# The sample's two attention items joined into one, and the down matmuls spread over seven items

## Chip, cores and metric

The kernel runs on the eight cores of one Trainium2 chip. Every core takes one prompt sequence of 2048 tokens and four sample streams of 64 tokens through all four layers; the cores exchange nothing, and each reads all the weights from HBM. The metric is the device time of the slowest core in microseconds (us), median of several runs.

## The reference, cut to what matters

```python
def layer(x, mem_k, mem_v, cache_k, cache_v, conv_state, ...):
    u = rms_norm(x, attn_norm_g) @ w_in
    q, k, v, cb, cc, cx, mq = jnp.split(u, SPLIT_IDX, axis=-1)
    ...
    # prompt: chunks of 64, each reads two earlier chunks and itself;
    # sample: 64 new tokens read 128 cached keys and each other
    a = sink_attention(q, k, v, sinks, valid)     # exp(s) / (sum exp(s) + exp(sink))
    cy = cb * causal_conv(cc * cx, conv_state, conv_w)
    mo = memory_attention(mq, mem_k, mem_v)       # 256 memory tokens, plain softmax
    mix = concat[rms_norm(a), rms_norm(cy), rms_norm(mo)]
    h = x + mix @ w_out
    gate, up = jnp.split(rms_norm(h, ffn_norm_g) @ w_gate_up, 2, axis=-1)
    return h + (silu(gate) * up) @ w_down
```

Width 1024, 8 query heads on 2 key heads of 64, 4 memory heads of 64, feed-forward width 2816. The window attention adds the exponential of a learned sink to its denominator; the memory attention adds nothing.

## The kernel before

**Steps.** A core works on groups of T = 576 tokens, 512 of the prompt (`TP`) and 64 of one sample stream. There are four groups and four layers, so 16 steps; `ORDER` interleaves two groups, so that step s and step s - 1 belong to different groups. Within a step TensorE (PE) does the input products, the attention, the output product and the up products (22 tiles of 128 rows, `NJ`). The down product of step s - 1 (`down`, the matmuls of the line `ps[0] <- act, w`) is not done by itself: it is cut up and laid between the attention items of step s, so that PE has work while ScalarE (ACT) and VectorE (DVE) do the softmax. Step 0 has no down product to lay there.

**Attention items.** `ITEMS` lists them. `w0` to `w3` are the four 128-token blocks of the prompt's window attention, `m0` and `m1` the memory attention of the prompt (two heads each), `ws` the window attention of the 64 sample tokens and `ms` their memory attention. For item k PE does `scores(s, k)` into banks 1 and 2 (half of the heads in each, on half of the array's rows), ACT does `exps` into the bf16 tiles `pT` (for `ws` into `pTs`), PE does `values` into bank 3, which yields the raw sums in one half of the partitions and the denominators in the other. For window items DVE adds the sink (`denominators`, den <- ps, esink) and ACT moves the values out (`weigh`, a_f <- ps); for memory items ACT takes the logarithm of the denominators straight from PSUM and DVE moves the values (`lift`, pb <- ps). ACT then has 1/den by Ln and Exp, and DVE multiplies (`divide`). PE runs scores one item ahead of values.

**Down matmuls.** `down` is a generator of 352 matmuls: 16 chains of 22, chain i being output chunk i // 2 and half i % 2 of the tokens. All use PSUM tensor ps0, the even chains one bank of it and the odd chains the other, so chain i cannot start before DVE has added chain i - 2 to the residual (`xadd`, x <- ps, x, 128x288). `FILL` says how many matmuls are laid at each place: entries 0 and 1 ahead of the items, entry 2 + k after the values of item k. What is left follows the last sums. DVE's place for each xadd is worked out from `FILL` in its own `attention`: after the denominators or lift of item k it does the xadds that are due at (done + 14) // 22, after the masks (done + 20) // 22, after the divide (done + 28) // 22, where done is the number of matmuls laid before the values of item k. An engine's instructions run in the order of the program text; they wait on semaphores and nothing passes another.

**Norm of the attention output.** ACT squares a_f (`a0`, `a1`: two squares of 1152 columns), DVE folds each into `sqs`, PE sums over the partitions (`sums`), ACT makes the factor (`rsqrt`), DVE scales into `mx` (`out_scale`), which the output product reads; the same for the memory half (`mem`). In between ACT also squares the residual of the next step (`xsquare`, places in `XSQUARE`), DVE gathers these squares (`xgather`, xa <- xa, 128x1152), and after item 5 (`CONV`) DVE scales the convolution's output (mx <- yb, two instructions). In step 15 there is no next step, so xsquare and xgather fall away.

Of the kernel before, what the change touches and what calls it, by code (L numbers as in the profile page):

```python
# [7 lines left out]
BF16 = mybir.dt.bfloat16  # L8
# [19 lines left out]
ITEMS = ["w0", "m0", "w1", "w2", "w3", "ws", "m1", "ms"]  # L28
# [7 lines left out]
FILL = [16, 12, 28, 28, 28, 28, 28, 28, 48, 56]  # L36
# [83 lines left out]
def build_program():  # L120
# [45 lines left out]
    with ExitStack() as es:  # L166
# [26 lines left out]
        pTs = [sb("pTs%d" % i, [128, 512], BF16) for i in range(2)]  # L193
# [89 lines left out]
        def place_of(k, h=None):  # L283

            item, lo = ITEMS[k], slice(0, 128) if h is None else slice(64 * h, 64 * h + 64)
            if item == "ms":
                return pb[lo, :, TP:T]
            if item[0] == "m":
                return pb[lo, int(item[1]), 0:TP]
            return a_f[lo, :, TP:T] if item == "ws" else a_f[lo, :, 128 * int(item[1]):128 * int(item[1]) + 128]  # L290

        def raw_values(s, k, h):

            item = ITEMS[k]
            n = {"ms": 128, "ws": 256}.get(item, 512)
            v = ps[value_bank(s, k)][64 * h:64 * h + 64, 512 * h:512 * h + n]
            if item == "ms":
                return v.rearrange("p (c t) -> p c t", c=2)
            return v if item[0] == "m" else v.rearrange("p (a t) -> p a t", a=4)
# [16 lines left out]
        def tensor_program(e):  # L316
# [96 lines left out]
            def scores(s, k):  # L413
# [9 lines left out]
                if item[0] == "w" and item != "ws":  # L423
                    p = int(item[1])
                    qc = 128 * p
                    for kd in range(0 if 4 * g + p > 0 else 1, 2):
                        for h in range(2):
                            lo = slice(64 * h, 64 * h + 64)
                            if kd:
                                keys = kh[lo, qc:qc + 128]  # L430
                            elif p:
                                keys = kh[lo, qc - 128:qc]
                            else:
                                keys = kcar[l][lo, :]
                            m = e.matmul(ps[us[h]][:, 512 * kd:512 * kd + 512], keys, uq[lo, 0:4, qc:qc + 128], start=True, stop=True,  # L435
                                         tile_position=(64 * h, 0))
                elif item == "ws":
                    w.wait_ge(*ld_c["kcT"].at(s))
                    for kd in range(2):
                        for h in range(2):  # L440
                            lo = slice(64 * h, 64 * h + 64)
                            keys = kh[lo, 448:576] if kd else kcT[lo, :]
                            m = e.matmul(ps[us[h]][:, 256 * kd:256 * kd + 256], keys, uq[lo, 0:4, TP:T], start=True, stop=True,
                                         tile_position=(64 * h, 0))
                elif item == "ms":
                    w.wait_ge(*v_uq.at(s, "m1"))
                    w.wait_ge(*ld_c["mkcT"].at(s))
                    for c in range(2):
                        for kt in range(2):
                            for h in range(2):  # L450
                                lo = slice(64 * h, 64 * h + 64)
                                m = e.matmul(ps[us[h]][:, 128 * c + 64 * kt:128 * c + 64 * kt + 64], mkcT[lo, c, 128 * kt:128 * kt + 128],
                                             uq[lo, 4 + c, TP:T], start=True, stop=True, tile_position=(64 * h, 0))
# [13 lines left out]
            def values(s, k):  # L467
# [7 lines left out]
                if item == "ws":  # L475
                    w.wait_ge(*ld_c["vc"].at(s))
                    for h in range(2):
                        for kd in range(2):
                            m = e.matmul(ps[u][:, 512 * h:512 * h + 256], vones(4 if kd else 9, h), pTs[h][:, 256 * kd:256 * kd + 256],  # L479
                                         start=kd == 0, stop=kd == 1)  # L480
                        m.then_inc(*mm_pv.mark(s, k, h))
                elif item == "ms":
                    for i in range(4):
                        w.wait_ge(*ld_mvc[i].at(s))
                    for h in range(2):
                        for c in range(2):
                            for kt in range(2):
                                m = e.matmul(ps[u][:, 512 * h + 64 * c:512 * h + 64 * c + 64], vones(26 + 2 * kt + c, h),
                                             pp[h][:, 0, 128 * c + 64 * kt:128 * c + 64 * kt + 64], start=kt == 0, stop=kt == 1)
                        m.then_inc(*mm_pv.mark(s, k, h))  # L490
# [17 lines left out]
                free[u] = [a_dln.at(s, k), v_lift.at(s, k)] if item[0] == "m" else [v_den.at(s, k), a_lift.at(s, k)]  # L508
# [21 lines left out]
            def attention(s):  # L530
# [17 lines left out]
                for k in range(NI):  # L548
# [115 lines left out]
        def scalar_program(e):  # L664
# [93 lines left out]
            def exps(s, k):  # L758
# [3 lines left out]
                for h in range(2):  # L762
                    u, p = 1 + h, pT[2 * (k % 2) + h]
                    if item == "ws":
                        e.activation(out=pTs[h][:, 0:256], in_=ps[u][:, 0:256], func=AF.Exp, scale=0.125)
                        m = e.activation(out=pTs[h][64:128, 256:512], in_=ps[u][64:128, 256:512], func=AF.Exp, scale=0.125)
                    else:
                        if k > 1:
                            w.wait_ge(*mm_pv.at(s, k - 2, h))
                        if item == "ms":  # L770
                            m = e.activation(out=p[:, 0, 0:256], in_=ps[u][:, 0:256], func=AF.Exp, scale=0.125)
                        else:
                            k0 = 1 if k == 0 and g == 0 else 0
                            m = e.activation(out=p[:, k0:2, :], in_=u2(u, 512)[:, k0:2, :], func=AF.Exp, scale=0.125)  # L774
                    m.then_inc(*a_exp.mark(s, k, h))

            def weigh(s, k):

                item = ITEMS[k]
                n = {"ms": 128, "ws": 256}.get(item, 512)  # L780
# [45 lines left out]
            def attention(s):  # L826
# [10 lines left out]
                for k in range(NI):  # L837
# [92 lines left out]
        def vector_program(e):  # L930
# [184 lines left out]
            def denominators(s, k):  # L1115

                l = ORDER[s][1]
                n = 256 if ITEMS[k] == "ws" else 512
# [4 lines left out]
                for h in range(2):  # L1123
# [13 lines left out]
            def divide(s, k):  # L1137

                item = ITEMS[k]
                n = {"ms": 128, "ws": 256}.get(item, 512)  # L1140
                o, d = place_of(k), den[k % 2][:, 0:n]
                if item == "ms":
                    d = d.rearrange("p (c t) -> p c t", c=2)
                elif item[0] == "w":
                    d = d.rearrange("p (a t) -> p a t", a=4)
                if item[0] == "m":
                    w.wait_ge(*v_lift.at(s, k))
                w.wait_ge(*a_den.at(s, k))
                e.tensor_tensor(out=o, in0=o, in1=d, op=ALU.mult).then_inc(*v_at.mark(s, k))  # L1149
# [17 lines left out]
            def attention(s):  # L1167
# [13 lines left out]
                for k in range(NI):  # L1181
                    done = sum(FILL[:2 + k])
                    if ITEMS[k][0] == "w":
                        denominators(s, k)
                    else:
# [19 lines left out]
                out_scale(s, "a", 0, 2)  # L1205
# [4 lines left out]
                out_scale(s, "a", 2, 4)  # L1210
# [422 lines left out]
```

## Time and profile before

| | |
|---|---|
| three runs | 3088.12, 3087.96 and 3627.21 us; median 3088.12 |
| profiled execution, slowest core | span 3100.5 us (cores from 3083.9 to 3100.5) |
| PE | busy 3041.9 us, 98% of the span, 24610 matmuls |
| PE weight loads | 2323.4 us, 75% |
| DVE | 1485.1 us, 48% |
| ACT | 1393.6 us, 45% |
| GpSimd (issues the weight DMAs) | 496.1 us, 16% |

The execution that was profiled has its span and no other time of its own; the three runs were made without the profiler. A busy engine is one with an instruction in work; matmuls overlap, so PE's busy time is near the span whenever it never waits. A time after a row's name is in us unless it is marked ns.

### The profile page before, as it was taken

The page shows a single profiled execution, that of the slowest core. Times are in us where ns is not written, and L with a number is a line of the kernel's source. Part 1 is how long each engine was busy: PE and PEld are TensorE (multiplying, and loading weights), DVE is VectorE, ACT ScalarE, POOL GpSimd, SP SyncE. Part 2 cuts the span into 40 slices and gives each one's busy share as a digit, 9 for nine tenths or more (in the row PEclk, how much of TensorE's full clock was granted, in tenths as well). Part 3 has the DMA queues.
Part 4 walks back from the last instruction along what each step waited for, and adds up shares of the span by engine and source line. Part 5 has one row for each costly group of instructions (what it writes and reads, how often), then busy time and mean ns, then how long its engine had stood idle before and what let it go on. Part 6 is the DMA issues. An engine that isn't in the chain of part 4 may idle for free.

```text
span 3100.5 us, 65038 instructions; the slowest of 8 cores (3083.9 to 3100.5 us)
## 1 busy us (share of the span) xinstructions
PE 3041.9 (98%) x24610; PEld 2323.4 (75%) x24610; DVE 1485.1 (48%) x2573; ACT 1393.6 (45%) x2087; POOL 496.1 (16%) x908
## 2 busy tenths in 40 slices
PE   6799999999999999999999999999999999999999
PEld 4477777777777777777777777777777777777777
DVE  4635536265362744626355362553626446263431
ACT  5626436164551645426364362644516354362520
POOL 1111212111121211212111121111112112121111
PEclk9799999999999999999999999999999999999999
DMA  9497979879698796979979798796988969789786
GB/s 197 72 135 106 159 110 142 129 115 158 105 141 123 121 156 99 148 129 170 164 130 161 115 139 129 117 134 108 142 124 123 141 101 149 113 133 139 125 139 116
DMA packets 163309, 407.57 MB, mean 131 GB/s; under 512 B 48192, under 2 KB 56768, under 8 KB 163008
## 3 DMA queue, kind: packets, MB, share of 16 engines
q0 software_dynamic: 142464, 378.59, 81.1%
q1 hardware_dynamic: 20544, 24.82, 2.8%
q8 instruction: 207, 3.39, 0.4%
q14 instruction: 94, 0.77, 0.1%
HBM read 768.73 MB, written 14.20 MB: 253 GB/s over the span
## 4 chain that ended last, share of the span: by engine, by line
PE 97%; ACT 1%; DVE 1%; issue 1%; DMA 0%; SPq 0%; ACTq 0%; DVEq 0%
PE ps L337 66%; PE ps L522 22%; PE ps L506 2%; PE ps L347 2%; PE ps L378 1%; PE ps L435 1%; PE ps L496 1%; PE ps L461 1%; PE ps L479 0%; DMA x<-xT 0%; PE ps L402 0%; PE ps L395 0%; ACT pT L774 0%; DVE mx L935 0%; DVE xa L935 0%
## 5 line engine op out<-in xcount | busy, mean ns | idle before, releaser
L337 PE MATMUL ps<-mx,w 128*128 128x288 bf16 x13312 | 1658.4, 288 | 7.1 <-DVE mx L935 3.8
L337 PEld LDWEIGHTS ps<-mx,w 128*128 128x128 bf16 x13312 | 1307.2, 98 | 351.9 <-issue 15.3
L1334 DVE TENSOR_TENSOR act<-ps,rs 128x576 bf16<-128x576 f32 x352 | 266.6, 758 | 979.7 <-PE ps L337 954.0
L522 PE MATMUL ps<-act,w 128*128 128x288 bf16 x5632 | 719.3, 286 | 0.0
L881 ACT ACTIVATE rs<-ps 128x576 f32<-128x576 f32 x352 | 229.2, 651 | 1077.0 <-PE ps L337 1076.8
L522 PEld LDWEIGHTS ps<-act,w 128*128 128x128 bf16 x5632 | 549.2, 98 | 161.0 <-issue 6.5
L1386 POOL DMA_DIRECT2D w<-WA x536 | 285.5, 534 | 1730.6 <-PE ps L337 1353.8
L337 PE MATMUL ps<-xa,w 128*128 128x288 bf16 x3328 | 432.2, 288 | 1.0 <-DVE xa L935 1.0
L337 PEld LDWEIGHTS ps<-xa,w 128*128 128x128 bf16 x3328 | 326.3, 98 | 88.9 <-issue 2.6
L1386 POOL DMA_DIRECT2D w<-WD x256 | 135.3, 528 | 849.8 <-PE ps L337 433.8
L774 ACT ACTIVATE pT<-ps 128x1024 bf16<-128x1024 f32 (+1 forms) x192 | 182.4, 1002 | 34.3 <-PE ps L435 31.4
L681 ACT ACTIVATE rs<-ps 128x576 f32<-128x576 f32 x191 | 123.4, 646 | 134.4 <-PE ps L347 133.9
L1165 DVE TENSOR_TENSOR x<-ps,x 128x288 f32<-128x288 f32 x256 | 116.3, 455 | 120.8 <-PE ps L522 117.4
L692 ACT ACTIVATE uq<-ps 128x576 bf16<-128x576 f32 x128 | 82.5, 644 | 152.5 <-PE ps L337 152.5
L683 ACT ACTIVATE rs<-rs 128x576 f32<-128x576 f32 x191 | 130.5, 683 | 17.7
L935 DVE SCALAR_TENSOR_TENSOR uq<-uq,gtab_sb,rs 128x576 bf16<-128x576 bf16 x96 | 78.4, 817 | 108.1 <-ACT rs L683 108.0
L1264 DVE TENSOR_TENSOR x<-ps,x 128x576 f32<-128x576 f32 x120 | 90.1, 753 | 63.8 <-PE ps L337 63.0
L1125 DVE TENSOR_TENSOR den<-ps,esink 64x512 f32<-64x512 f32 (+1 forms) x160 | 101.6, 635 | 36.6 <-PE ps L506 33.1
L1149 DVE TENSOR_TENSOR a_f<-a_f,den 128x512 f32<-128x512 f32 (+1 forms) x80 | 51.1, 639 | 107.2 <-ACT den L798 107.2
L935 DVE SCALAR_TENSOR_TENSOR mx<-x,gtab_sb,rs 128x576 bf16<-128x576 f32 (+1 forms) x136 | 98.4, 776 | 6.0 <-ACT rs L899 5.6
L935 DVE SCALAR_TENSOR_TENSOR xa<-x,gtab_sb,rs 128x576 bf16<-128x576 f32 x128 | 98.1, 808 | 2.5 <-ACT rs L683 2.5
L792 ACT ACTIVATE a_f<-ps 64x512 f32<-64x512 f32 (+1 forms) x160 | 87.3, 546 | 1.3
(131 smaller groups left out, 1796.2 us busy)
## 6 DMA issues: line engine op xcount, KB each, us to landing
w<-WA POOLq DMA_DIRECT2D x536, 512.0 KB, 7.8
w<-WD POOLq DMA_DIRECT2D x256, 352.0 KB, 4.8
x<-xT SPq DMA_DIRECT2D x16, 576.0 KB, 9.3
yT<-x SPq DMA_DIRECT2D x15, 576.0 KB, 7.7
mkcTs<-mkcT POOLq DMA_DIRECT2D x16, 128.0 KB, 9.7
vall<-mvc POOLq DMA_DIRECT2D x64, 32.0 KB, 8.9
x<-memT SPq DMA_DIRECT2D x4, 256.0 KB, 10.2
o_mk<-den SPq DMA_DIRECT2D x8, 128.0 KB, 9.5
```

What stands on the lines that cost most here:

```text
L337: m = e.matmul(ps[u][:, 512 * b:512 * b + H], wv[:, kc, co:co + 128], src[:, kc, H * si:H * si + H], start=kc == 0, stop=kc == 7)
L522: m = e.matmul(ps[0][:, 512 * si:512 * si + H], wv[:, k % 11, :], act[:, k, H * si:H * si + H], start=k == 0, stop=k == NJ - 1)
L681: e.activation(out=halves(r[:]), in_=u2(u), func=AF.Ln, bias=EPS).then_inc(*a_ln.mark(*key))
L683: e.activation(out=r[:], in_=r[:], func=AF.Exp, scale=-0.5).then_inc(*a_rs.mark(*key))
L774: m = e.activation(out=p[:, k0:2, :], in_=u2(u, 512)[:, k0:2, :], func=AF.Exp, scale=0.125)
L881: e.activation(out=halves(r[:]), in_=u2(UPS[j % 2][0]), func=AF.Silu).then_inc(*a_silu.mark(s, j))
L935: e.scalar_tensor_tensor(out=out, in0=in_, scalar=col, in1=r, op0=ALU.mult, op1=ALU.mult).then_inc(sem, by)
L1125: m = e.tensor_tensor(out=den[k % 2][64 * h:64 * h + 64, 0:n].rearrange("p (a q) -> p a q", a=4), in0=ps[value_bank(s, k)][64 - 64 * h:128 ...
L1165: e.tensor_tensor(out=o, in0=ps[0][:, 512 * si:512 * si + H], in1=o, op=ALU.add).then_inc(*v_x.mark("dn", s, c, si))
L1264: e.tensor_tensor(out=o, in0=u2(TURN[c % 4]), in1=o, op=ALU.add).then_inc(*v_x.mark("out", s, c))
L1334: e.tensor_tensor(out=halves(act[:, j, :]), in0=u2(UPS[j % 2][1]), in1=halves(rs[rs_slot.get((s, "silu", j), 0)][:]), op=ALU.mult).then_in ...
L1386: e.dma_start(out=wb[n % NW][:, 0:src.shape[-1]], in_=src).then_inc(*ld_w[n % NW].mark(n))
```

## The change

The items `ws` and `ms` become one item `s` at position 5, followed by `m1`, so there are seven items. Its scores and values are the same matmuls as those of `ws` and `ms` (four window matmuls of 256 columns and eight memory matmuls of 64 for each), but the scores go into one pair of banks: window scores against the cached keys in columns 0 to 255, memory scores in 256 to 511, window scores against the new keys in 512 to 767. One exponential of 512 columns takes the first two, and one of 256 the third. The values of `s` lie side by side in bank 3, 256 window and 128 memory columns. DVE adds the sink to the window denominators and copies the memory denominators beside them, so that one Ln and one Exp of 384 columns serve both. ACT moves the window values, DVE the memory values, after ACT. `FILL` is new. The sums of `a` move behind the last item, the factor of `a` behind the square of `mem`, and the scaling of `a` is done in one piece. `XADD`, `XSQUARE` and `CONV` stay. The diff below shows, in this order, the tables, PE's `values` and `attention`, ACT's `exps` and `attention`, and DVE's `denominators`, `lift`, `divide` and `attention`.

```diff
-ITEMS = ["w0", "m0", "w1", "w2", "w3", "ws", "m1", "ms"]
+ITEMS = ["w0", "m0", "w1", "w2", "w3", "s", "m1"]
-FILL = [16, 12, 28, 28, 28, 28, 28, 28, 48, 56]
+FILL = [16, 12, 31, 31, 31, 31, 31, 46, 28, 44]
...
-                free[u] = [a_dln.at(s, k), v_lift.at(s, k)] if item[0] == "m" else [v_den.at(s, k), a_lift.at(s, k)]
+                free[u] = {"m": [a_dln.at(s, k), v_lift.at(s, k)], "w": [v_den.at(s, k), a_lift.at(s, k)],
+                           "s": [v_lift.at(s, k), a_lift.at(s, k)]}[item[0]]
...
                     fill(FILL[2 + k])
-                    if k == NI - 2:
-                        bank(1)
-                        w.wait_ge(*v_sqs.at(s, "a0"))
-                        sums(1, ones512, sqs[1], *mm_ns.mark(s, "a0"), last=False)
-                        w.wait_ge(*v_sqs.at(s, "a1"))
-                        sums(1, ones512, sqs[0], *mm_ns.mark(s, "a1"), first=False)
-                        free[1] = a_ln.at(s, "a")
+                bank(1)
+                w.wait_ge(*v_sqs.at(s, "a0"))
+                sums(1, ones512, sqs[1], *mm_ns.mark(s, "a0"), last=False)
+                w.wait_ge(*v_sqs.at(s, "a1"))
+                sums(1, ones512, sqs[0], *mm_ns.mark(s, "a1"), first=False)
+                free[1] = a_ln.at(s, "a")
+                fill(FILL[2 + NI])
                 w.wait_ge(*v_sqs.at(s, "mem"))
...
-                    if item == "ws":
-                        e.activation(out=pTs[h][:, 0:256], in_=ps[u][:, 0:256], func=AF.Exp, scale=0.125)
-                        m = e.activation(out=pTs[h][64:128, 256:512], in_=ps[u][64:128, 256:512], func=AF.Exp, scale=0.125)
+                    if k > 1:
+                        w.wait_ge(*mm_pv.at(s, k - 2, h))
+                    if item == "s":
+                        e.activation(out=p[:, 0, :], in_=ps[u][:, 0:512], func=AF.Exp, scale=0.125)
+                        m = e.activation(out=pTs[h][64:128, :], in_=ps[u][64:128, 512:768], func=AF.Exp, scale=0.125)
...
-                    if k == NI - 1:
-                        w.wait_ge(*mm_ns.at(s, "a1"))
-                        rsqrt(1, (s, "a"), v_mx.at(s, "a", 3))
-                    if not SQ_FIRST:
-                        weigh(s, k)
+                    weigh(s, k)
+                    if k in XSQUARE and more:
+                        xsquare(s + 1, XSQUARE.index(k))
                     if k == NI - 2:
-                        w.wait_ge(*v_at.at(s, ITEMS.index("ws")))
+                        w.wait_ge(*v_at.at(s, k))
                         w.wait_ge(*v_sqs.at(s, "conv"))
                         square(sq[1][:], a_f[:, 0:2, :], s, "a0")
                         w.wait_ge(*v_add.at(s - 1, "h3"))
                         square(sq[0][:], a_f[:, 2:4, :], s, "a1")
-                    if SQ_FIRST:
-                        weigh(s, k)
-                    if k in XSQUARE and more:
-                        xsquare(s + 1, XSQUARE.index(k))
                 w.wait_ge(*v_at.at(s, NI - 1))
                 w.wait_ge(*v_sqs.at(s, "a0"))
                 square(sq[1][:], pb[:, :, 0:T], s, "mem")
+                w.wait_ge(*mm_ns.at(s, "a1"))
+                rsqrt(1, (s, "a"), v_mx.at(s, "a", 3))
...
+                    if ITEMS[k] == "s":
+                        m = e.tensor_copy(out=den[k % 2][64 * h:64 * h + 64, 256:384],
+                                          in_=ps[value_bank(s, k)][64 - 64 * h:128 - 64 * h, 512 * h + 256:512 * h + 384])
...
+                if ITEMS[k] == "s":
+                    w.wait_ge(*a_lift.at(s, k))
+                    for h in range(2):
+                        lo = slice(64 * h, 64 * h + 64)
+                        m = e.tensor_copy(out=pb[lo, :, TP:T], in_=ps[value_bank(s, k)][lo, 512 * h + 256:512 * h + 384].rearrange(
+                            "p (c t) -> p c t", c=2))
+                    m.then_inc(*v_lift.mark(s, k))
+                    return
...
+                if item == "s":
+                    mo = pb[:, :, TP:T]
+                    e.tensor_tensor(out=mo, in0=mo, in1=den[k % 2][:, 256:384].rearrange("p (c t) -> p c t", c=2), op=ALU.mult)
...
-                    if ITEMS[k][0] == "w":
+                    if ITEMS[k][0] != "m":
                         denominators(s, k)
-                    else:
+                    if ITEMS[k][0] != "w":
                         lift(s, k)
...
-                out_scale(s, "a", 0, 2)
                 w.wait_ge(*a_sq.at(s, "mem"))
                 w.wait_ge(*mm_ns.at(s, "a0"))
                 fold(sq[1], 1, s, "mem")
                 xadds(XADD[0])
-                out_scale(s, "a", 2, 4)
+                out_scale(s, "a", 0, 4)
                 xadds(XADD[1])
```

How the order of instructions changes is shown at two places; line numbers of the changed kernel differ by a few from those of before.

PE in step 1, from the last scores but two to the sums of `mem`. L522 (L514 after) are down matmuls, L443 and L452 (L438 and L446) the scores of the sample, L479 and L488 (L475 and L479) its values, L461 and L496 (L455 and L487) scores and values of `m1`, L347 (L342) the sums. Before:

```order
L443 MATMUL ps<-uq,kh 128x256 x2
L506 MATMUL ps<-pT,vall 128x512 x4
L522 MATMUL ps<-act,w 128x288 x28
L461 MATMUL ps<-uq,mkh 128x512 x4
L479 MATMUL ps<-pTs,vall 128x256 x4
L522 MATMUL ps<-act,w 128x288 x28
L452 MATMUL ps<-uq,mkcTs 128x64 x8
L496 MATMUL ps<-pT,vall 128x512 x4
L522 MATMUL ps<-act,w 128x288 x48
L347 MATMUL ps<-sqs,ones 128x288 x4
L488 MATMUL ps<-pT,vall 128x64 x8
L522 MATMUL ps<-act,w 128x288 x56
```

And after:

```order
L455 MATMUL ps<-uq,mkh 128x512 x4
L475 MATMUL ps<-pT,vall 128x256
L475 MATMUL ps<-pTs,vall 128x256
L479 MATMUL ps<-pT,vall 128x64 x4
L475 MATMUL ps<-pT,vall 128x256
L475 MATMUL ps<-pTs,vall 128x256
L479 MATMUL ps<-pT,vall 128x64 x4
L514 MATMUL ps<-act,w 128x288 x46
L487 MATMUL ps<-pT,vall 128x512 x4
L514 MATMUL ps<-act,w 128x288 x28
L342 MATMUL ps<-sqs,ones 128x288 x4
L514 MATMUL ps<-act,w 128x288 x44
```

The values of `m1` now stand behind the 229th down matmul of the step (16 + 12 + 5 x 31 + 46) and no longer behind the 196th; the sums of `a` stand behind the 257th and no longer behind the 244th.

DVE in step 5, around the last two items. L1165 (L1162 after) is an xadd, L1134 (L1130) the lift of `m1`, L935 (L920) from yb the scaling of the convolution, L943 (L928) the folds `a0` and `a1`, L947 (L932) the xgather. Before:

```order
L1149 TENSOR_TENSOR a_f<-a_f,den1 128x4x64
L935 SCALAR_TENSOR_TENSOR mx<-yb,gtab_sb,rs0 128x576 x2
L1134 COPY pb<-ps3 64x512 x2
L1165 TENSOR_TENSOR x6<-ps0,x6 128x288
L1149 TENSOR_TENSOR pb<-pb,den0 128x512
L1165 TENSOR_TENSOR x6<-ps0,x6 128x288
L943 TENSOR_TENSOR sqs1<-sq1 128x576
L943 TENSOR_TENSOR sqs0<-sq0 128x576
L947 TENSOR_TENSOR xa<-xa 128x1152
L1134 COPY pb<-ps3 64x2x64 x2
L1165 TENSOR_TENSOR x6<-ps0,x6 128x288 x2
```

And after:

```order
L1124 COPY pb<-ps3 64x2x64 x2
L1162 TENSOR_TENSOR x6<-ps0,x6 128x288
L1145 TENSOR_TENSOR pb<-pb,den1 128x2x64
L1146 TENSOR_TENSOR a_f<-a_f,den1 128x4x64
L920 SCALAR_TENSOR_TENSOR mx<-yb,gtab_sb,rs0 128x576 x2
L928 TENSOR_TENSOR sqs1<-sq1 128x576
L928 TENSOR_TENSOR sqs0<-sq0 128x576
L932 TENSOR_TENSOR xa<-xa 128x1152
L1130 COPY pb<-ps3 64x512 x2
L1162 TENSOR_TENSOR x6<-ps0,x6 128x288 x2
L1146 TENSOR_TENSOR pb<-pb,den0 128x512
```

The xadd of chain 9, the second L1165 of the first list, stood ahead of the folds and the xgather. It is the first of the two in the second list's last-but-one row, behind the folds, the xgather and the lift of `m1`.

## Rows read from the trace of the kernel before

**Rows 1.** The page: its first line, and the down matmuls among the costliest groups.

```profile
span 3100.5 us, 65038 instructions; the slowest of 8 cores (3083.9 to 3100.5 us)
...
L522 PE MATMUL ps<-act,w 128*128 128x288 bf16 x5632 | 719.3, 286 | 0.0
```

**Rows 2.** Spans and granted TensorE clock, medians of the two dies.

```profile
die 0 (median of its cores): 3100.1 us, clock 0.985
die 1 (median of its cores): 3084.4 us, clock 0.991
```

**Rows 3.** PE's waits over the whole span: total, times, longest.

```profile
PE ps L347 <- DVE sqs L943: 26.5, 5, 15.9
PE ps L435 <- ACT pT L774: 4.5, 2, 3.6
```

**Rows 4.** Chain that ended last, step 7: start, us, what.

```profile
1410.85 0.32 PE ps L443 x4
1411.17 0.97 PE ps L506 x4
1412.14 3.43 PE ps L522 x28
1415.57 0.54 PE ps L461 x4
1416.11 0.54 PE ps L479 x4
...
1420.08 0.22 PE ps L452 x8
```

**Rows 5.** ACT in step 7 by time (start, us, line), then two of its groups.

```profile
1416.21 1.94 ACT L774 ACTIVATE pT<-ps 128x1024 bf16<-128x1024 f32 x2
1418.04 0.76 ACT L792 ACTIVATE a_f<-ps 64x256 f32<-64x256 f32 x2
1418.83 0.42 ACT L795 ACTIVATE den<-den 128x256 f32<-128x256 f32 x1
...
1419.66 1.15 ACT L686 ACTIVATE xa<-x 128x1152 f32<-128x1152 f32 x1
...
L765 ACT ACTIVATE pTs<-ps 128x256 bf16<-128x256 f32 x32 | 12.3, 384 | 1.1 <-PE ps L443 0.3
...
L774 ACT ACTIVATE pT<-ps 128x512 bf16<-128x512 f32 x8 | 4.3, 594 | 0.4 <-PE ps L435 0.4
```

**Rows 6.** DVE in step 7 by time.

```profile
1417.01 0.86 DVE L1125 TENSOR_TENSOR den<-ps,esink 64x256 f32<-64x256 f32 x2
...
1419.85 0.42 DVE L1149 TENSOR_TENSOR a_f<-a_f,den 128x256 f32<-128x256 f32 x1 [1.49 <-ACT den L798]
1420.19 1.54 DVE L935 SCALAR_TENSOR_TENSOR mx<-yb,gtab_sb,rs 128x576 bf16<-128x576 f32 x2
1421.66 1.38 DVE L1134 COPY pb<-ps 64x512 f32<-64x512 f32 x2
...
1424.32 0.46 DVE L1165 TENSOR_TENSOR x<-ps,x 128x288 f32<-128x288 f32 x1
...
1425.71 0.76 DVE L943 TENSOR_TENSOR sqs<-sq 128x576 bf16<-128x576 f32 x1 [0.27 <-ACT sq L686]
1426.39 1.35 DVE L947 TENSOR_TENSOR xa<-xa 128x1152 f32<-128x1152 f32 x1
1427.87 0.59 DVE L1134 COPY pb<-ps 64x128 f32<-64x128 f32 x2
```

**Rows 7.** PE in step 15 by time, core 1.

```profile
2959.16 1.00 PE L337 MATMUL ps<-mx,w 128*128 128x288 bf16 x6 [1.91 <-DVE x L1307]
2960.51 5.32 PE L337 MATMUL ps<-mx,w 128*128 128x288 bf16 x26 [0.35 <-DVE mx L935]
...
2967.77 7.40 PE L337 MATMUL ps<-mx,w 128*128 128x288 bf16 x25 [1.81 <-DVE mx L935]
```

**Rows 8.** PE in step 15 by time, core 5.

```profile
2944.00 0.91 PE L337 MATMUL ps<-mx,w 128*128 128x288 bf16 x6 [1.91 <-DVE x L1307]
2945.36 3.65 PE L337 MATMUL ps<-mx,w 128*128 128x288 bf16 x26 [0.44 <-DVE mx L935]
```

**Rows 9.** Core 1 in step 15: stretch, busy times, PEclk.

```profile
2961.00:2963.00 2.00, 2.00 (x11) 1.27 (x12) 1.10 (x2) 0.00 (x0) 0.00 (x0) 0.57 1.11 186
```

More of the change, by code:

```diff
@@ L192, in build_program @@
         pT = [sb("pT%d" % i, [128, 2, 512], BF16) for i in range(4)]
-        pTs = [sb("pTs%d" % i, [128, 512], BF16) for i in range(2)]
+        pTs = [sb("pTs%d" % i, [128, 256], BF16) for i in range(2)]
         den = [sb("den%d" % i, [128, 512], F32) for i in range(2)]
@@ L436, in scores @@
                                          tile_position=(64 * h, 0))
-                elif item == "ws":
+                elif item == "s":
                     w.wait_ge(*ld_c["kcT"].at(s))
@@ L442, in scores @@
                             keys = kh[lo, 448:576] if kd else kcT[lo, :]
-                            m = e.matmul(ps[us[h]][:, 256 * kd:256 * kd + 256], keys, uq[lo, 0:4, TP:T], start=True, stop=True,
+                            m = e.matmul(ps[us[h]][:, 512 * kd:512 * kd + 256], keys, uq[lo, 0:4, TP:T], start=True, stop=True,
                                          tile_position=(64 * h, 0))
-                elif item == "ms":
                     w.wait_ge(*v_uq.at(s, "m1"))
@@ L451, in scores @@
                                 lo = slice(64 * h, 64 * h + 64)
-                                m = e.matmul(ps[us[h]][:, 128 * c + 64 * kt:128 * c + 64 * kt + 64], mkcT[lo, c, 128 * kt:128 * kt + 128],
+                                m = e.matmul(ps[us[h]][:, 256 + 128 * c + 64 * kt:320 + 128 * c + 64 * kt], mkcT[lo, c, 128 * kt:128 * kt + 128],
                                              uq[lo, 4 + c, TP:T], start=True, stop=True, tile_position=(64 * h, 0))
@@ L474, in values @@
                     w.wait_ge(*(v_msk.at(s, k, h) if item in ("w0", "w1", "w2", "w3") else a_exp.at(s, k, h)))
-                if item == "ws":
+                if item == "s":
                     w.wait_ge(*ld_c["vc"].at(s))
[L477 to L482, printed above, removed]
                     for i in range(4):
@@ L485, in values @@
                     for h in range(2):
+                        for kd in range(2):
+                            e.matmul(ps[u][:, 512 * h:512 * h + 256], vones(4 if kd else 9, h), pTs[h][:] if kd else pp[h][:, 0, 0:256],
+                                     start=kd == 0, stop=kd == 1)
                         for c in range(2):
                             for kt in range(2):
-                                m = e.matmul(ps[u][:, 512 * h + 64 * c:512 * h + 64 * c + 64], vones(26 + 2 * kt + c, h),
-                                             pp[h][:, 0, 128 * c + 64 * kt:128 * c + 64 * kt + 64], start=kt == 0, stop=kt == 1)
+                                m = e.matmul(ps[u][:, 512 * h + 256 + 64 * c:512 * h + 320 + 64 * c], vones(26 + 2 * kt + c, h),
+                                             pp[h][:, 0, 256 + 128 * c + 64 * kt:320 + 128 * c + 64 * kt], start=kt == 0, stop=kt == 1)
                         m.then_inc(*mm_pv.mark(s, k, h))
@@ L763, in exps @@
                     u, p = 1 + h, pT[2 * (k % 2) + h]
-                    if item == "ws":
-                        e.activation(out=pTs[h][:, 0:256], in_=ps[u][:, 0:256], func=AF.Exp, scale=0.125)
-                        m = e.activation(out=pTs[h][64:128, 256:512], in_=ps[u][64:128, 256:512], func=AF.Exp, scale=0.125)
-                    else:
[L768 to L771, printed above, removed]
-                        else:
-                            k0 = 1 if k == 0 and g == 0 else 0
-                            m = e.activation(out=p[:, k0:2, :], in_=u2(u, 512)[:, k0:2, :], func=AF.Exp, scale=0.125)
+                    if k > 1:
[3 more added lines that the diff above has]
+                        m = e.activation(out=pTs[h][64:128, :], in_=ps[u][64:128, 512:768], func=AF.Exp, scale=0.125)
+                    else:
+                        k0 = 1 if k == 0 and g == 0 else 0
+                        m = e.activation(out=p[:, k0:2, :], in_=u2(u, 512)[:, k0:2, :], func=AF.Exp, scale=0.125)
                     m.then_inc(*a_exp.mark(s, k, h))
@@ L779, in weigh @@
                 item = ITEMS[k]
-                n = {"ms": 128, "ws": 256}.get(item, 512)
+                n = 384 if item == "s" else 512
                 d = den[k % 2]
@@ L1117, in denominators @@
                 l = ORDER[s][1]
-                n = 256 if ITEMS[k] == "ws" else 512
+                n = 256 if ITEMS[k] == "s" else 512
                 if k < 2 and s in (0, *(t + 1 for t in MEMSTEP)):
@@ L1139, in divide @@
                 item = ITEMS[k]
-                n = {"ms": 128, "ws": 256}.get(item, 512)
+                n = 256 if item == "s" else 512
                 o, d = place_of(k), den[k % 2][:, 0:n]
-                if item == "ms":
-                    d = d.rearrange("p (c t) -> p c t", c=2)
-                elif item[0] == "w":
+                if item[0] != "m":
                     d = d.rearrange("p (a t) -> p a t", a=4)
-                if item[0] == "m":
+                if item[0] != "w":
                     w.wait_ge(*v_lift.at(s, k))
                 w.wait_ge(*a_den.at(s, k))
+                if item == "s":
+                    mo = pb[:, :, TP:T]
+                    e.tensor_tensor(out=mo, in0=mo, in1=den[k % 2][:, 256:384].rearrange("p (c t) -> p c t", c=2), op=ALU.mult)
                 e.tensor_tensor(out=o, in0=o, in1=d, op=ALU.mult).then_inc(*v_at.mark(s, k))
```

10 lines of the change are left out of this document (2 added, 8 removed).

## Prediction

> **What bounds the kernel now.** I read the page first, then the cores, PE's waits, the chain, and last ACT and DVE by time in one ordinary step. The reader should see that PE is the bound almost everywhere. The 5632 down matmuls, all laid between attention items, have 0.0 us of idle time before them [rows 1]. PE's waits over the whole span come from a few places, above all the start and step 0, where no down matmuls fill in: the two largest sums are 26.5 and 4.5 us, in 5 and 2 waits [rows 3]. In the chain of step 7 every piece of the attention stage is PE's, without a gap [rows 4]. So work taken from ACT and DVE is worth nothing in steps 1 to 15 by itself; what counts there is PE's own time and whether PE begins to wait. The dies differ by 15.7 us in the profiled execution [rows 2]; the median of the runs, 3088.12 us, is near the faster die, 3084.4 us. I work out a difference and add it to 3088.1.
>
> **PE's own work.** No matmul is added or removed. 28 down matmuls take 3.43 us, 0.1225 each [rows 4]. Small groups carry a fixed part: 4 score matmuls of 512 columns in two pairs take 0.54 and those of 256 columns 0.32, so 256 columns less a pair save 0.22 for two pairs and about 0.10 is left over; the 8 of 64 columns take 0.22, also about 0.11 more than their columns; the 4 value matmuls of 256 columns take 0.54 where their columns need 0.43 [rows 4]. One score group and one value group fewer save 2 x 0.11 = 0.2 us a step. Joint scores are then 0.32 + 0.22 - 0.11 = 0.43 us, joint values 0.54 + 0.21 = 0.75 (8 x 64 columns at the same rate). Over 15 steps: 3 us gained.
>
> **ACT's and DVE's work.** ACT's exponentials for the sample were six of at most 0.38 each, about 2.2; now they are 2 x (0.594 + 0.38) = 1.95 [rows 5], and one Ln and one Exp disappear. DVE does the same lifts and divides and adds two copies of about 0.29 each (the lift's two, 0.59 [rows 6]). All this lies beside PE's 3.80 us of fill an item (31 x 0.1225), so I cost it at nothing, with one exception.
>
> **The exception: the adds that free ps0.** PE may start chain i only when xadd(i - 2) is done. DVE's place for xadd(9) moves. Chain 9 is complete at the 220th down matmul of the step, and chain 11 starts at the 242nd. Before, DVE did xadd(9) right after the divide of `m1`, at 1424.32 [rows 6], ahead of the folds, the xgather and the last lift. Now at item 5 done is 183, (183 + 28) // 22 = 9, so only xadds 0 to 8 are due; xadd(9) comes due at item 6 (done 229), where it stands behind two convolution scalings, two folds, the xgather and the lift of `m1`. I work both sides out for step 7 in the trace's own time.
>
> PE: the item loop began at 1391.04 (1410.85 less four items of 4.94, 0.05 more for the first). An item is now 0.54 + 0.97 + 3.80 = 5.31 us [rows 4]. Item 0 takes 5.37, items 1 to 3 15.93, item 4 (joint scores) 0.43 + 0.97 + 3.80 = 5.20, so the scores of `m1` start at 1417.54. Then 0.54 + 0.75 + 46 x 0.1225 brings 1424.47 at the 229th matmul; the values of `m1` take 0.86 to 0.97; 13 more matmuls, 1.59, and PE stands before chain 11 at 1426.9 to 1427.0.
>
> ACT: the exponentials of `m1` start 0.1 after their scores, 1418.18, and take 1.83 until the next instruction (1416.21 to 1418.04). The moves of the window values take 0.79 (1418.04 to 1418.83). Ln and Exp took 0.83 for 256 columns until the square started at 1419.66; for 384 columns I add 0.105 each, half the step from 0.384 to 0.594 us between the exponentials of 256 and 512 columns, which makes 1.04 [rows 5]. The denominators are ready at about 1421.9. Now xsquare, 1.17 until the next (1419.66 and after), then the squares of `a0` and `a1`, 1.1 to 1.15 each: they end at 1424.15 and 1425.25.
>
> DVE: two divides at 1421.95 for 0.28 + 0.42 us, until 1422.65; the convolution scalings 1.47 (1420.19 to 1421.66), until 1424.12; fold `a0` after its square; fold `a1` waits for 1425.25 and takes 0.68 until the next (1425.71 to 1426.39), until 1425.95; xgather 1.28 on its own row's 1.35 less the overlap, until 1427.2; lift of `m1` 1.41 (1421.66 and its 1.38), until 1428.6; xadd(9) 0.46, until 1429.1 [rows 6]; 0.1 for the signal. PE resumes at 1429.2 and has waited **2.2 us**.
>
> The wait is not given back: nothing later in the step limited PE, and the next stage is PE's own work again. What is queued behind: PE's last 15 matmuls of that fill, the sums of `a`, 44 down matmuls, the sums of `mem`; DVE's tail is then xadd(9) and (10), fold `mem`, four scalings of 0.77, the xgather and two scalings, done at about 1440.5, while PE reaches the output product at 1443.4. So no second wait follows. The other xadds have room: the tightest are xadd(3), done at 1404.7 for a chain that starts at 1405.6, and xadd(8), done at 1421.9 for 1423.3. Steps 1 to 14 run alike: 14 x 2.2 = 30.8 us. Step 15 has no xsquare and no xgather; there the same working gives xadd(9) at 1427.5 and a wait of 0.6 us.
>
> Step 0 has no down matmuls, so it runs at ACT's and DVE's pace. There the saving of ACT's last item is largely given back by the lift of `m1` now behind the xgather, and by the factor of `a` behind the square of `mem`; I take 0, with 3 us either way as bounds (one item's exponentials and Ln/Exp of [rows 5], gained or lost).
>
> Sum without the clock: 3088.1 - 3 + 30.8 + 0.6 = 3116.5 us.
>
> **What the wait does to TensorE's clock.** In step 15 PE waits 1.91 us, works, and waits 0.35; then 26 matmuls take 5.32 us on core 1 [rows 7] and the granted clock is 0.57 in that stretch [rows 9], which is mostly the 1.2 GHz level. On core 5, after the same two waits, the 26 matmuls take 3.65 us [rows 8]: the clock stayed at 2.4 GHz. The difference, 1.67 us, is what one fall costs. After the next wait, 1.81 us, 25 matmuls take 7.40 us on core 1 [rows 7]. So waits as short as the predicted one do lower the clock, not every time. I take 1.4 us a wait (five falls in six; the slowest core counts): 14 x 1.4 = 20 us. **Forecast: 3116.5 + 20 = 3136 us**, 1.6% slower. The bounds of this term are 0 and two stretches, 3.3 us a wait, 47 us.
>
> The Trainium skill ("TensorE: Matmul & The Clock Gate", HAM oscillation) ties the fall of the clock to idle gaps longer than either of those waits. By that rule the sum would stay at 3116.5. The trace disagrees on core 1.
>
> **Rivals.**
> 1. *The clock holds.* PE waits 2.2 us a step but the matmuls around it are dense. For it: core 5's row [rows 8]. Against it: core 1's [rows 7, 9]. Time 3116.5 us. The page's rule above would make this the case.
> 2. *No wait arises.* DVE reaches xadd(9) in time, because ACT's squares end sooner than I put them, or my item count on PE is short. It would need 2.2 us out of a chain of 11.6 us (from 1417.54 to 1429.2) whose parts are single rows; a tenth off each gives 1.2 us back, not 2.2. Then only the 3 us of PE's own work count: 3085 us, not slower than before.
> 3. *Over 2% slower.* Each wait costs two stretches at 1.2 GHz, since PE's first matmuls after it are few and core 1 stayed low for 7.40 us after its second wait [rows 7]. Mechanism and place are the same, price 2.2 + 3.3 us a step: 3088.1 - 3 + 31.4 + 47 = 3163 us. It decides over 2% (above 3150 us) from 4.6 us a step.
>
> **How the numbers follow.** The forecast's own case (wait, clock falls most times) has 0.58, rival 1 0.13, rival 2 0.13, rival 3 0.16. A change of 2% is about what a measurement of this kernel can tell from none: 3026 to 3150 us. Over 2% slower is rival 3 and the edge of the forecast, 0.18; over 2% faster has no mechanism, 0.01; within 2%, 0.81. The range leaves out most of rival 2 and the far end of rival 3: 3106 to 3162 us. The low end is a wait of 1.5 us with the clock held.
>
> **What would show it.** In the trace after: PE waits of about 2.2 us before the down matmuls, released by DVE's xadd (x <- ps, x), 14 times, beginning about 2.5 us after the values of `m1` start; on DVE the order xgather, lift, xadd with no idle time between; the folds waiting for ACT's second square; the granted clock at 0.5 in a stretch of a few us right after the wait in most steps; attention groups on PE 0.2 us a step shorter. Wrong would be: no such wait (rival 2), a full clock after it (rival 1), or a wait before the sums of `a`, which I expect to find their fold ready (done 1425.95, asked for after 1430).

## The result and the profile after

The changed kernel takes 3136.14 us against 3088.04 us for the kernel before on the same chip: ratio 1.0155, 95% interval 1.0139 to 1.0171. It is 48 us slower, and 3136 us was forecast. Times are medians of all runs, and the ratios leave out runs in which a die was held at a lower clock; for e4 and e7, where only two and one of four remain, I give the lowest time and no ratio.

PE's waits in the profiled execution after (line, what it waited for: total, times, longest). The second answers to [rows 3].

```profile
PE ps L514 <- DVE x L1162: 32.9, 15, 2.3
PE ps L342 <- DVE sqs L928: 25.4, 5, 16.2
```

The first line did not exist before. PE waits 15 times for an xadd, 32.9 us in all, and the largest of its other waits are near what they were. In the page the down matmuls now have 32.9 us of idle time where they had 0.0 [rows 1], and the chain that ended last is no longer almost all PE (the first line below, by engine):

```profile
PE 92%; ACT 3%; DVE 2%; issue 2%; DMA 0%; DVEq 0%; ACTq 0%; SPq 0%
...
L514 PE MATMUL ps<-act,w 128*128 128x288 bf16 x5632 | 734.9, 290 | 32.9 <-DVE x L1162 32.9
```

PE in step 7 (start, us, line, tile, count, idle time before and its releaser). It stands beside [rows 4]; the trace runs 12.8 to 12.9 us later than the one before.

```profile
1430.32 0.61 PE L455 MATMUL ps<-uq,mkh 64*128 64x512 bf16 x4
...
1437.18 1.03 PE L487 MATMUL ps<-pT,vall 128*128 128x512 bf16 x4
1438.04 1.76 PE L514 MATMUL ps<-act,w 128*128 128x288 bf16 x13
1442.08 3.62 PE L514 MATMUL ps<-act,w 128*128 128x288 bf16 x15 [2.28 <-DVE x L1162]
1445.49 0.75 PE L342 MATMUL ps<-sqs,ones 128*128 128x288 bf16 x4
1446.08 5.55 PE L514 MATMUL ps<-act,w 128*128 128x288 bf16 x44
```

The scores of `m1` start at 1430.32. Its values and 13 down matmuls end near 1439.8, at the start of chain 11, and PE waits 2.28 us. The 15 matmuls behind take 3.62 us, where 15 at full clock take 2.00 (step 10, below).

ACT and DVE in the same step, by time (beside [rows 5, 6]):

```profile
1432.86 0.76 ACT L781 ACTIVATE a_f<-ps 64x256 f32<-64x256 f32 x2
1433.64 0.52 ACT L784 ACTIVATE den<-den 128x384 f32<-128x384 f32 x1
...
1434.69 1.15 ACT L678 ACTIVATE xa<-x 128x1152 f32<-128x1152 f32 x1
1435.74 2.20 ACT L678 ACTIVATE sq<-a_f 128x1152 f32<-128x1152 f32 x2
```

```profile
1434.88 0.29 DVE L1145 TENSOR_TENSOR pb<-pb,den 128x128 f32<-128x128 f32 x1
...
1435.43 1.54 DVE L920 SCALAR_TENSOR_TENSOR mx<-yb,gtab_sb,rs 128x576 bf16<-128x576 f32 x2
1436.99 0.76 DVE L928 TENSOR_TENSOR sqs<-sq 128x576 bf16<-128x576 f32 x1
1438.12 0.76 DVE L928 TENSOR_TENSOR sqs<-sq 128x576 bf16<-128x576 f32 x1 [0.36 <-ACT sq L678]
1438.79 1.35 DVE L932 TENSOR_TENSOR xa<-xa 128x1152 f32<-128x1152 f32 x1
1440.06 1.39 DVE L1130 COPY pb<-ps 64x512 f32<-64x512 f32 x2
1441.48 0.82 DVE L1162 TENSOR_TENSOR x<-ps,x 128x288 f32<-128x288 f32 x2
```

The reader can walk the predicted chain: window values lifted at 1432.86, Ln at 1433.64, the xsquare at 1434.69, the two squares of `a`; on DVE the divide, the convolution scalings, fold `a0`, fold `a1` after 0.36 us of waiting for its square, then xgather, lift and the two xadds back to back. The first xadd ends near 1441.9 and PE goes on at 1442.08.

The granted clock around that wait, and in step 10 (windows; PEclk is the last number but two):

```profile
1438.00:1440.00 2.00, 1.80 (x14) 1.17 (x12) 1.89 (x2) 1.68 (x3) 0.00 (x0) 1.00 1.09 353
1442.00:1445.00 3.00, 2.92 (x13) 1.90 (x14) 0.90 (x2) 1.16 (x1) 0.00 (x0) 0.54 1.02 145
1446.00:1448.00 2.00, 2.00 (x18) 1.61 (x17) 1.30 (x3) 1.52 (x3) 0.88 (x2) 1.00 0.87 192
2014.00:2016.00 2.00, 2.00 (x18) 1.59 (x17) 0.70 (x2) 1.15 (x1) 0.00 (x0) 1.00 0.49 96
```

It is 1.00 ahead of the wait, 0.54 behind it, which is mostly the 1.2 GHz level, and 1.00 again from 1446. In step 10 the same wait is followed by full clock (last row), and by 15 matmuls in 2.00 us (PE by time):

```profile
2013.89 2.00 PE L514 MATMUL ps<-act,w 128*128 128x288 bf16 x15 [2.28 <-DVE x L1162]
```

What a step costs in each case can be read from the starts of the up products, 704 matmuls each, in the chain that ended last on core 3:

```profile
1503.84 86.36 PE ps L332 x704
...
1694.48 86.35 PE ps L332 x704
...
1884.99 86.40 PE ps L332 x704
...
2073.93 86.40 PE ps L332 x704
```

From 1503.84 to 1694.48 are 190.64 us, with a fall of the clock; from 1884.99 to 2073.93 are 188.94, without. The difference, 1.70 us, is the price of a fall. On core 3 the 15 matmuls behind the wait took over 2.5 us in 11 of the 14 steps and 2.00 us in three; over all eight cores in 80 of 112.

The falls follow a pattern. On core 3 the 15 matmuls take 3.62, 3.13, 2.61 and 2.00 us in steps 7 to 10: the low stretch begins later behind each wait, until one step is spared. Right behind the wait of step 9 the clock is still 1.00 for a microsecond (1823.3 to 1824.3), behind that of step 7 it averages 0.63 from 1442 to 1443. What moves this from step to step is not shown by any run here.

### The profile page after: what moved, and what is told of

It reads as the page before. It is cut to its first block, busy times and chain, and to the rows that moved or that the text cites. A ratio compares the mean times of both kernels' runs of the same rounds, so it can differ in the third digit from the quotient of the medians.

```text
span 3134.9 us, 64813 instructions; the slowest of 8 cores (3131.4 to 3134.9 us)
## 1 busy us (share of the span) xinstructions
PE 3043.1 (97%) x24610; PEld 2326.4 (74%) x24610; DVE 1492.4 (48%) x2605; ACT 1378.6 (44%) x2007; POOL 495.7 (16%) x908
## 4 chain that ended last, share of the span: by engine, by line
PE 92%; ACT 3%; DVE 2%; issue 2%; DMA 0%; DVEq 0%; ACTq 0%; SPq 0%
PE ps L332 65%; PE ps L514 19%; PE ps L497 2%; PE ps L342 2%; PE ps L373 1%; PE ps L430 1%; ACT sq L678 1%; DVE pb L1130 1%; ACT pT L763 1%; DVE xa L932 1%; PE ps L455 1%; PE ps L487 0%; ACT xa L678 0%; DMA x<-xT 0%; ACT a_f L781 0%
## 5 line engine op out<-in xcount | busy, mean ns | idle before, releaser
L514 PE MATMUL ps<-act,w 128*128 128x288 bf16 x5632 | 734.9, 290 | 32.9 <-DVE x L1162 32.9
L514 PEld LDWEIGHTS ps<-act,w 128*128 128x128 bf16 x5632 | 553.8, 99 | 204.6 <-issue 43.5
L1162 DVE TENSOR_TENSOR x<-ps,x 128x288 f32<-128x288 f32 x256 | 115.1, 456 | 94.9 <-PE ps L514 90.6
L920 DVE SCALAR_TENSOR_TENSOR uq<-uq,gtab_sb,rs 128x576 bf16<-128x576 bf16 x96 | 78.5, 817 | 107.7 <-ACT rs L675 107.5
L920 DVE SCALAR_TENSOR_TENSOR mx<-x,gtab_sb,rs 128x576 bf16<-128x576 f32 (+1 forms) x136 | 98.5, 777 | 5.7 <-ACT rs L884 5.1
L920 DVE SCALAR_TENSOR_TENSOR xa<-x,gtab_sb,rs 128x576 bf16<-128x576 f32 x128 | 98.1, 808 | 2.5 <-ACT rs L675 2.5
```

The lines of the kernel that those rows point to most:

```text
L514: m = e.matmul(ps[0][:, 512 * si:512 * si + H], wv[:, k % 11, :], act[:, k, H * si:H * si + H], start=k == 0, stop=k == NJ - 1)
L920: e.scalar_tensor_tensor(out=out, in0=in_, scalar=col, in1=r, op0=ALU.mult, op1=ALU.mult).then_inc(sem, by)
L1162: e.tensor_tensor(out=o, in0=ps[0][:, 512 * si:512 * si + H], in1=o, op=ALU.add).then_inc(*v_x.mark("dn", s, c, si))
```

## Experiments

Two theories stood against each other in most of these. Mine: the 48 us are the wait for xadd(9) and the fall of the clock behind it. The rival: the joint item, or what moved with it, costs time by itself, wherever xadd(9) stands.

### e1: xadd(9) early

```diff
                         out_scale(s, "conv", 0, 2)
+                        xadds(10)
                     if k == NI - 2:
```

> The changed kernel with one line added: DVE does xadd(9) right after the convolution scalings of item 5, ahead of the folds, the xgather and the lift of m1. Theory (the wait for xadd(9) and the clock fall behind it are the whole loss): no PE wait on an xadd above 0.2 us, no fall of the clock in steps 1 to 15, 3088 - 3.5 = 3084 to 3086 us, ratio to before 0.998 to 1.000. Rival A (the joint item or the sums of a moved behind it cost PE time by themselves): a part of the 48 us stays, over 3095 us. Rival B (one wait goes, another comes late, the fold of a1 or the last lift): waits of PE before the sums of a, 3095 us or more.

Measured: 3088.56 us against 3087.62 us for the kernel before in that call, ratio 0.9997 (0.9984 to 1.0011). One line on DVE takes the whole 48 us back, with the joint item, its fills and the moved sums in place. That rules out rival A, and no wait appears before the sums of `a` (rival B). The time is 2.6 us above the top of my bracket, so the gain that I expected did not come. The waits and PE in step 7 show a large part of the reason:

```profile
PE ps L514 <- DVE x L1162: 2.3, 14, 0.2
```

```profile
1417.81 3.59 PE L514 MATMUL ps<-act,w 128*128 128x288 bf16 x28
...
1427.37 1.02 PE L514 MATMUL ps<-act,w 128*128 128x288 bf16 x7
1428.55 5.55 PE L514 MATMUL ps<-act,w 128*128 128x288 bf16 x44 [0.16 <-DVE x L1162]
```

PE waits 0.16 us before chain 14, once in each of 14 steps: xadd(12) stands behind the four scalings of `a`, which are now one piece. In the changed kernel the large wait ahead of it had hidden this.

### e2: xgather behind the xadds

```diff
-                    if k == NI - 2 and more:
-                        xgather(s + 1, 1)
...
+                    if k == NI - 1 and more:
+                        xgather(s + 1, 1)
```

The second place is after the divide of item k and the xadds behind it.

> The changed kernel with the xgather moved behind the xadds and the divide of m1, so that the chain ahead of xadd(9) is 1.28 us shorter. Theory: the wait falls from 2.28 to 1.0 us in steps 1 to 14. In step 15 a wait of 0.95 us was followed by 15 matmuls in 2.00 us on the cores that show the whole group, which is the 2.4 GHz level, so the clock should hold: 3136 - 14 x 1.28 - 18.7 = 3099 to 3101 us. Rival A (the clock falls after waits of 1 us too): 3118 us. Rival B (xadd(9) is not held up by DVE's order but by ACT's chain or PE's own chain): the wait stays 2.28 us, 3136 us.

Measured: 3100.94 us, ratio 1.0043 (1.0026 to 1.0060). PE in step 7:

```profile
1420.74 1.76 PE L514 MATMUL ps<-act,w 128*128 128x288 bf16 x13
1423.51 2.00 PE L514 MATMUL ps<-act,w 128*128 128x288 bf16 x15 [1.02 <-DVE x L1162]
```

Taking 1.28 us of DVE work out of the chain takes 1.26 us off the wait. So DVE's order in front of xadd(9) sets the wait. And the clock holds: behind every one of these waits, on all eight cores, the matmuls run at full rate. The sum, 14 x 1.01 + 0.95 - 3 = 12 us, accounts for 12 of the 13 us measured.

### e3: PE works while it would wait

```diff
                         for k in range(NJ):
...
+                            if k == 0 and (c, si) == (5, 1) and s < LAST - 1:
+                                bank(2)
+                                for _ in range(18):
+                                    e.matmul(ps[2][:, 0:H], ones512[:], act[:, 0, 0:H], start=True, stop=True)
                             if k == 0:
                                 bank((0, si))
```

> The changed kernel with 18 extra matmuls of 288 columns (ones times a piece of act, into a bank nobody reads then) ahead of chain 11 in steps 1 to 14. PE still has to wait for xadd(9), but works 18 x 0.1225 = 2.2 us of that time. Theory (the idle time lowers the clock, and that is 19 us of the 48): remaining wait about 0.1 us, the 15 matmuls behind it in 2.00 us in every step, 3117 to 3119 us. Rival (the clock falls for another reason, or the clock fall costs nothing on the path): 3136 us.

Measured: 3118.73 us, ratio 1.0094 (1.0063 to 1.0124). PE in step 7:

```profile
1429.61 1.76 PE L518 MATMUL ps<-act,w 128*128 128x288 bf16 x13
1431.20 2.37 PE L513 MATMUL ps<-act,ones 128*128 128x288 bf16 x18
1433.65 2.00 PE L518 MATMUL ps<-act,w 128*128 128x288 bf16 x15
```

PE goes on to chain 11 no earlier than it would have (4.04 us after the start of the 13 matmuls, as in the changed kernel), but it has worked meanwhile, and the 15 matmuls take 2.00 us. The 17.4 us between 3136.14 and 3118.73 are what the lower clock costs. The two times are from different calls, in which the kernel before took 3088.04 and 3087.62 us, so that half a microsecond of this is uncertain.

### e4: the kernel before with xadd(9) late

```diff
-                    xadds((done + 28) // 22)
+                    xadds((done + 28) // 22 - (k == NI - 2))
...
                     if k == NI - 2 and more:
                         xgather(s + 1, 1)
+                    xadds((done + 28) // 22)
```

> The kernel before, two attention items and the old fills, with only xadd(9) moved on DVE from behind the divide of m1 to behind the folds and the xgather. Theory: xadd(9) ends near 1428.1 in step 7 where PE wants chain 11 at 1426.75: a wait of about 1.4 us in steps 1 to 14, 20 us, and a fall of the clock in some of them, 0 to 1.7 us each: 3108 to 3131 us. Rival (the loss needs the joint item or the moved sums): 3088 us, no wait.

Measured: 3114.41 us at the lowest (3114.75 in the next), against 3087.62 us for the kernel before in that call. PE in step 7 on core 0:

```profile
1431.09 0.41 PE L522 MATMUL ps<-act,w 128*128 128x288 bf16 x2 [1.34 <-DVE x L1165]
1431.33 0.65 PE L347 MATMUL ps<-sqs,ones 128*128 128x288 bf16 x4
1432.24 0.39 PE L488 MATMUL ps<-pT,vall 128*128 128x64 bf16 x8 [0.26 <-issue]
1432.47 7.02 PE L522 MATMUL ps<-act,w 128*128 128x288 bf16 x56
```

With two separate attention items and the old fills, moving xadd(9) behind the xgather alone costs 27 us. A wait of 1.34 us stands before chain 11 (1.40 and 1.61 in two of the steps), 19.1 us in 14 waits, and the clock holds (1.00 in the windows of that core, a mean of 0.991 over the span where the changed kernel has 0.986). The values of `ms`, which stood close behind the sums before, show 0.26 us of idle time too, so that the wait costs more than itself: the up products of steps 7 and 8 start 188.67 us apart (1491.79 and 1680.46), 1.9 us more than before, and fourteen such steps make 26 of the 27 us. The fall in some steps, which I had allowed for, did not come. So the joint item is not needed for a loss of this kind.

### e5: both xadds early

The edit of e1, and:

```diff
-                out_scale(s, "a", 0, 4)
+                out_scale(s, "a", 0, 3)
                 xadds(XADD[1])
+                out_scale(s, "a", 3, 4)
```

> The kernel of e1 with xadd(12) moved too: the scaling of a is cut 3 + 1 and the xadd stands between. In e1 PE still waited 0.16 us for xadd(12) in 14 steps, which took back 2.3 us of the 3 us that the joint item saves PE. Theory: no PE wait on an xadd in steps 1 to 15, 2 us below e1, 3085 to 3087 us, ratio to before 0.998 to 1.000. Rival (the joint item's saving on PE is not there at all): same as e1, 3088 us.

Measured: 3087.69 us against 3088.09 us, ratio 0.9990 (0.9970 to 1.0009). PE has no wait on an xadd left. The time is 0.7 us above my bracket and only 0.3 below the rival's, so it cannot tell whether the joint item saves PE anything. The traces can. Starts of the up products on core 3, here and then in the kernel before:

```profile
2039.07 86.42 PE ps L332 x704
...
2225.58 86.36 PE ps L332 x704
...
2412.04 86.37 PE ps L332 x704
```

```profile
1860.13 86.36 PE ps L337 x704
...
2046.83 86.41 PE ps L337 x704
```

A step takes 186.5 us here and 186.7 before, between two steps at full clock. So the joint item's saving of about 0.2 us a step is seen on PE in the trace. Seven of the eight cores' spans are 3080.4 to 3083.7 us, core 0's is 3086.2. Over nine runs the median span of a core is 3082.1 us, against 3084.4 in thirteen of the kernel before, but the slowest core of a run is less than 1 us shorter on the mean, and it is not always the same core; the timed difference lies inside its interval. This was the version meant to beat both kernels. It beats the changed one by 48 us and is not told from the kernel before.

### e6: another pair of fills

```diff
-FILL = [16, 12, 31, 31, 31, 31, 31, 46, 28, 44]
+FILL = [16, 12, 31, 31, 31, 31, 40, 37, 28, 44]
```

> The changed kernel with two numbers of the fill table altered: 40 and 37 matmuls behind items 4 and 5 in place of 31 and 46. The formula then calls xadd(9) due right behind the divide of item 5 (done 192, (192 + 28) // 22 = 10), ahead of the convolution scalings, the folds and the xgather. Theory (the loss is the place of xadd(9) in DVE's order, which the table sets): no 2.3 us wait, 3086 to 3090 us, with at most 0.2 us a step on xadd(10), which now has little room. Rival (the later values of m1 and the later lift are the cause, whatever the order): a wait of 1 us or more on an xadd in each step, 3100 us or more.

Measured: 3104.59 us, ratio 1.0073 (1.0044 to 1.0103). PE in step 7 on core 6:

```profile
1428.71 1.02 PE L514 MATMUL ps<-act,w 128*128 128x288 bf16 x7
1429.93 2.85 PE L514 MATMUL ps<-act,w 128*128 128x288 bf16 x22 [0.20 <-DVE x L1162]
1433.14 2.00 PE L514 MATMUL ps<-act,w 128*128 128x288 bf16 x15 [0.36 <-DVE x L1162]
...
1436.63 5.55 PE L514 MATMUL ps<-act,w 128*128 128x288 bf16 x44 [0.39 <-DVE x L1162]
```

The large wait is gone, as the theory said: xadd(9) now stands behind the divide. But three small ones stand in its place, 0.20, 0.36 and 0.39 us before chains 12, 13 and 14, 13.2 us in 42 waits. The time is 15 us above my bracket and lies where I had put the rival, 3100 us or more, though no single wait reaches the rival's 1 us. So the rival has a part in this: the place of xadd(9) is not all that the table sets. The values of item 5 come nine matmuls later, and with them all of DVE's tail, while the values of `m1` stay where they were: DVE starts xadd(10) 5.18 us after they begin, in e1 4.29 us after. So every later xadd misses its chain by a little. The step is 1.4 us longer than in e5 (187.9 us), of which the listed waits are 0.95; the rest is not accounted for. The table can repair the one place and not the next three.

### e7: PE works through half of the wait

```diff
-                                for _ in range(18):
+                                for _ in range(9):
```

against e3.

> As e3 with 9 extra matmuls in place of 18: PE works 1.1 us of the wait for xadd(9) and idles about 1.2 us. Theory (the length of the idle time decides, and 1.34 us did not lower the clock in e4): remaining wait 1.18 us, the 15 matmuls behind it in 2.00 us, the same end as e3, 3117 to 3119 us. Rival (any wait behind that xadd lowers the clock, and e3 held it only because PE never idled): up to 3136 us.

Measured: 3119.04 us at the lowest. PE in step 7 on core 6:

```profile
1431.20 1.27 PE L513 MATMUL ps<-act,ones 128*128 128x288 bf16 x9
1433.65 2.00 PE L518 MATMUL ps<-act,w 128*128 128x288 bf16 x15 [1.18 <-DVE x L1166]
```

PE idles 1.18 us and the matmuls behind it take 2.00 us, in every step and on every core. The end is that of e3. So a wait on that semaphore does not lower the clock by itself; that it did so after 2.28 us of idle time and not after 1.18 fits its length. The length does not settle it alone, as 32 of the 112 waits of 2.28 us were spared.

## Why the prediction was right

**The wait.** The working put it at 2.2 us in steps 1 to 14. It is 2.28. Shifted by 12.87 us (the offset of the two traces at the item loop), the working has the scores of `m1` at 1430.41, ACT's exponentials at 1431.05, the end of the second square at 1438.12 and PE's restart at 1442.07; the trace has 1430.32, 1431.03, 1437.94 and 1442.08. e1, e2 and e4 show that the chain was named rightly: take xadd(9) out from behind it and the wait goes, shorten it and the wait shortens by as much, put xadd(9) behind it in the other kernel and a wait appears. The 0.08 us a wait by which it was too short make 1.1 us in 14 steps.

**Step 15.** Here the working missed: 0.6 us predicted, 0.95 measured. PE by time:

```profile
2962.27 2.00 PE L514 MATMUL ps<-act,w 128*128 128x288 bf16 x15 [0.95 <-DVE x L1162]
```

I had let ACT start the squares of `a` right after its Exp. Without the xsquare between them it waits 0.88 us for DVE's divide, and DVE's second fold then waits 0.36 us for its square. It is worth 0.35 us, once.

**PE's own work.** 0.2 us a step less was predicted. Before, the up products of steps 7 and 8 started 186.81 us apart in the trace; a step after with the wait and at full clock is 188.94 us, which is 0.15 less than 186.81 + 2.28. e5 has 0.2 us less with no wait. The whole 3 us were not seen in any time: e5's cores are 2.3 us shorter at the median, its timed median 0.4. One reading of the rows was loose: the last 352 of the 5632 down matmuls are step 15's own and lie between no items (they end with the span); nothing in the sum rests on it.

**Step 0.** I took 0 with 3 us either way. From the first scores of `w0` to the start of the last piece of the output product's first tile it takes 49.1 us after, 49.4 before.

**The clock.** This term was the one without a row of its own size. I took 1.4 us a wait, 20 us, from a price of 1.67 us and falls in five of six. The price was right (1.70). The falls were 11 of 14 on core 3 and 80 of 112 over the cores. e3 against the changed kernel measures the whole term at 17.4 us. So the size was 2 to 3 us too large. The sum without the clock, 3116.5, was 2.2 us too small against e3's 3118.73. The two errors nearly cancel; that the sum came out at 3136 to the microsecond is luck beyond about 3 us.

**The rule that was set against the forecast.** The Trainium skill ("TensorE: Matmul & The Clock Gate", HAM oscillation) ties the fall of the clock to idle gaps longer than 2.28 us. By that rule the clock would have held and the sum stayed at 3116.5 us; this case's trace disagrees, with 80 falls behind 112 such waits. The waits of 0.95, 1.01, 1.18 and 1.34 us lowered it in no step.

**Rivals.** Rival 1 (the clock holds) is what e2, e4 and e7 show for shorter idle times; for this one it held in 32 of 112 waits. Rival 2 (no wait) would have needed 2.2 us of error in the chain. Rival 3 (two stretches at 1.2 GHz a wait) did not happen: in step 7 the clock was back by 1446, 4 us after the wait, and a fall cost 1.70 us and not 3.3.

The accounts close to a microsecond or two: 32.9 us of waits, 17.4 of clock, less the 3 forecast of PE's own work (0.2 us a step in the trace), is 47.3 of the 48.1 us. What stays open is why e5, with 0.2 us less a step and a lower span on most cores, shows only 0.4 us in its timed median, and what decides which of the equal waits the clock falls behind.

## What to carry to other kernels

When one engine's work is cut into pieces and laid between another stage's steps, and a third engine's small instructions free its buffers, a change of the piece sizes can move those instructions past others on the third engine's queue. For each buffer, write down when it is wanted and what stands ahead of its release in that queue; here one row in the wrong place cost sixteen times what the change was forecast to save (48 us against 3). Mending that one place is not enough when what stands behind it has little room: e1 and e6 each left smaller waits. If TensorE must wait, the wait can cost more than its length (2.28 us, and 1.70 us more where the clock fell), so look at the granted clock behind it as well.

## What the runs showed of the hardware that was not expected

Idle time of TensorE in the middle of dense work: 0.95 us (step 15), 1.01 us (e2), 1.18 us (e7) and 1.34 us (e4) left the granted clock at 2.4 GHz; 2.28 us dropped it to 1.2 GHz behind 80 of 112 waits, for 1.7 us of loss each. In the kernel before, waits of 1.91 and 0.35 us close together did so on core 1, and about the same two did not on core 5 [rows 7 to 9]. Filling the wait with matmuls that nobody reads (e3), or half of it (e7), kept the clock and won 17 us of the 48 without removing the wait.
